# Ranks of the kinds of steps and the order of query tiles in the attention's schedule

### What does this kernel compute?

```python
s_c = einsum('bqhgd,bnhd->bhgqn', qg, kc);  p_c = masked_softmax(s_c, ...)      # compressed blocks
o_c = einsum('bhgqn,bnhd->bqhgd', p_c, vc)
_, idx = lax.top_k(score, min(N_SEL, ns))                                       # ranking of blocks
s_s = einsum('bqhgd,bhqnd->bhgqn', qg, k_sel); o_s = ...                        # selected blocks
s_w = einsum('bqhgd,bwhd->bhgqw', qg, kw);     o_w = ...                        # sliding window
o = gq[..., 0:1] * o_c + gq[..., 1:2] * o_s + gq[..., 2:3] * o_w
y = einsum('bte,ed->btd', concatenate([a_out, o * silu(b_gate)]), w_out)        # output projection
x = layer_norm(alpha * x + y)
```

### What was edited?

The scheduler's ranks change, the time that it leaves between two ranking steps falls from 1,000 to 200 ns, and query tile 3 comes after tiles 2, 1 and 0. No instruction is added or taken away.

```diff
-        UNITS = [(qt, gp, br) for qt in (3, 2, 1, 0, 4, 5, 6, 7) for gp in range(2) for br in (SELBR, WINB, CMPB)]
+        UNITS = [(qt, gp, br) for qt in (2, 1, 0, 3, 4, 5, 6, 7) for gp in range(2) for br in (SELBR, WINB, CMPB)]
...
-        RANK_LAG = 1000
+        RANK_LAG = 200
...
-        URGENT = {"PE": "SXTVY", "DVE": "PRMOQHXW", "ACT": "PXEW", "POOL": "CXAW"}
+        URGENT = {"PE": "SXYTV", "DVE": "RPMOXQHW", "ACT": "PEXW", "POOL": "CXAW"}
```

### What did one profiled run look like?

The page is one execution under the profiler, slowest core; times in us unless marked ns, Lnnn a source line. Parts: engine busy times, 40 slices in busy tenths (PEclk is TensorE's granted clock), DMA queues, the critical chain, the costliest instruction groups (busy, mean ns, idle before and its releaser), DMA issues.

```text
span 1160.6 us, 17849 instructions
## 1 busy us (share of the span) xinstructions
PE 1110.1 (96%) x7080; PEld 919.1 (79%) x7080; DVE 741.2 (64%) x1337; ACT 381.8 (33%) x812; POOL 369.4 (32%) x376
## 2 busy tenths in 40 slices
PE   7999999999999999989999989899999999999997
PEld 6888999999988755556655556688799999997884
DVE  3677889999983599656465536665655730258645
ACT  4202111123223566756456635401112121343000
POOL 4544620000003597654674454300012221317000
PEclk9999999999999999989999989999999999999999
DMA  7653512353220221140573063532131111142221
GB/s 247 229 164 112 182 37 56 88 174 110 52 42 1 69 70 55 40 143 2 197 245 105 1 219 109 151 121 73 42 112 37 54 36 34 28 145 91 109 91 46
DMA packets 85884, 113.67 MB, mean 98 GB/s; under 512 B 21952, under 2 KB 67144, under 8 KB 85727
## 3 DMA queue, kind: packets, MB, share of 16 engines
q1 hardware_dynamic: 71849, 69.51, 19.4%
q0 software_dynamic: 11776, 41.95, 10.5%
q10 hardware_dynamic: 2182, 1.16, 0.4%
HBM read 100.91 MB, written 16.64 MB: 101 GB/s over the span
## 4 chain that ended last, share of the span: by engine, by line
PE 83%; DVE 7%; POOL 3%; issue 3%; ACT 2%; DMA 1%; POOLq 0%; another core or an unknown queue 0%; SPq 0%; ACTq 0%; DVEq 0%
PE PS L697 25%; PE PS L1751 16%; PE PS L1930 15%; PE PS L1247 6%; PE PS L1261 6%; PE PS L1127 5%; PE PS L685 3%; PE PS L1165 2%; DVE ACC L557 1%; DVE XL L2104 1%; DMA XIN<-in_x_prompt 1%; PE PS L1910 1%; PE PS L1223 1%; PE PS L1171 1%; DVE GT L2099 1%
## 5 line engine op out<-in xcount | busy, mean ns | idle before, releaser
L604 DVE SCALAR_TENSOR_TENSOR Y<-U,SM,Y 128x1024 f32<-128x1024 f32 x120 | 147.9, 1293 | 0.3
L697 PE MATMUL PS<-XH,WH 128*128 128x352 f32 (+1 forms) x648 | 146.7, 331 | 0.0
L697 PE MATMUL PS<-XL,WH 128*128 128x352 f32 (+1 forms) x648 | 143.9, 326 | 0.0
L697 PE MATMUL PS<-XH,WL 128*128 128x352 f32 (+1 forms) x648 | 143.0, 325 | 0.0
L697 PEld LDWEIGHTS PS<-XH,WH 128*128 128x128 f32 (+1 forms) x648 | 107.7, 185 | 2.7
L697 PEld LDWEIGHTS PS<-XH,WL 128*128 128x128 f32 (+1 forms) x648 | 108.0, 185 | 1.4
L697 PEld LDWEIGHTS PS<-XL,WH 128*128 128x128 f32 (+1 forms) x648 | 107.8, 185 | 1.4
L2037 POOL TENSOR_TENSOR WL<-WRAW,WH 128x1024 fp32r<-128x1024 f32 x14 | 37.8, 2698 | 219.0 <-ACT WH L1982 219.0
L557 DVE SCALAR_TENSOR_TENSOR ACC<-PS,SM,ACC 128x508 f32<-128x508 f32 x124 | 86.9, 742 | 24.7 <-PE PS L685 21.2
L288 POOL TENSOR_TENSOR WL<-WRAW,WH 128x1024 fp32r<-128x1024 f32 x12 | 28.7, 2389 | 231.7 <-ACT WH L361 231.6
L1751 PE MATMUL PS<-WOH,XH 128*128 128x512 f32 (+1 forms) x288 | 92.2, 402 | 6.2 <-POOL WOL L1729 6.2
(11 more groups left out here) (319 smaller groups left out, 2069.6 us busy)
## 6 DMA issues: line engine op xcount, KB each, us to landing
WRAW<-in_w_in_even SPq DMA_DIRECT2D x16, 512.0 KB
WRAW<-in_w_in_odd SPq DMA_DIRECT2D x16, 512.0 KB, 3.9
TM<-in_state_win_kv SPq DMA_DIRECT2D x12, 512.0 KB
XIN<-in_x_prompt SPq DMA_DIRECT2D x8, 512.0 KB, 12.8
WRAW<-in_w_in_even SPq DMA_DIRECT2D x16, 256.0 KB
XR<-in_x_prompt SPq DMA_DIRECT2D x8, 512.0 KB, 3.5
layer_out<-R SPq DMA_DIRECT2D x8, 512.0 KB, 2.6
XR<-layer_out SPq DMA_DIRECT2D x8, 512.0 KB, 3.3
```

The source lines that it names most:

```text
L604: v.scalar_tensor_tensor(dst, src, CWT[:, i, t:t + 1], dst, ALU.mult, ALU.add).then_inc(s_cv, 1)
L697: ins = pe.matmul(PS[0:mcols, 3 * slot + c, 0:CH], w[:, slot, kk, 0:mcols], x[:, kk, c * CH:(c + 1) * CH], start=(kk == 0 and n == 0), sto ...
```

### How fast was the old version?

| | |
|---|---|
| median of 3 runs | 1163.05 us (1161.42 to 1163.34) |
| the profiled execution, its own time | 1162.3 us |
| its span | 1160.6 us |
| PE busy over the span | 1110.1 us, 96% |
| DVE, ACT, POOL busy | 64%, 33%, 32% |
| granted PE clock, mean | 0.987 |
| share of PE in the chain that ended last | 83% |

### What was expected?

PE was taken to bound this part, busy 347.83 of 370 us between 400 and 770 us. The sum 1163.05 + 5.8 + 1 - 4 gave 1165.9 us; the forecast was 1165.5 us, range 1156 to 1173 us.

### Did it help?

| | before | after |
|---|---|---|
| median of the timed runs | 1161.94 us (1159.37 to 1164.31, 26 runs) | 1166.50 us (1160.58 to 1170.48, 25 runs) |
| the profiled execution, its own time | 1162.3 us | 1162.6 us |
| its span | 1160.6 us | 1160.9 us |
| its mean granted clock | 0.987 | 0.986 |
| PE busy | 1110.1 us | 1108.2 us |

The account below looks back on a forecast made before the run.

Parts of the forecast that it names:

- the last values would end 5.8 us later: End of attention: both tiles' products come before the last turnings and values, which end about 5.8 us later; costs 5.8 us.
- PE would then idle for 9.9 us: Behind the last values: PE has nothing to do during the 9.9 us of splitting and weights, where it stood still 4.2.
- 1 us for the clock behind the longer gap: End of attention: perhaps 1 us of clock lost, on top of the 5.8 us.
- 4 us back for a better body: Outside the tail: 4 us of roughly 18 us of idle time saved by reciprocals first, shorter ranking and smaller first tile.
- The smaller first tile fills the pipeline sooner: Start of attention: the smaller first tile fills the pipeline sooner; one of three reasons for the 4 us, no own size.
- The shorter ranking lag lets the samples' chain begin earlier: Attention body: shorter ranking lets the samples' chain begin earlier; one of three reasons for the 4 us, no own size.
- Reciprocals first on DVE let POOL scale earlier: Attention body: reciprocals first on DVE let POOL scale earlier; one of three reasons for the 4 us, no own size.
- a body that would gain 12 us: Middle waits: earlier ranking and other order close them, with their clock loss, by 12 us, for 1158 us; faster chance 0.33.

### Why was the prediction right?

The main cause of the slowdown is the place of tile 1's output products. The scheduler now puts them ahead of the last turnings and values, so that nothing is left for PE in the 9.9 us in which the other engines split the attention's outputs and make the next weights. PE's wait there grew from 4.2 to 9.9 us. With this one block of 24 matmuls put back and all else left changed, the kernel went from 1.0032 to 0.9968 of before; with this block alone moved in the kernel before, it took 1.0042. The other parts of the change together gain 3.7 us against that; the whole measured 3.7 us slower.

Point by point:

- The prediction said that the last values would end 5.8 us later and that PE would then idle for 9.9 us. Right: the wait is 9.9 us in both kernels in which the block stands ahead, and 4.2 us in the changed kernel with the block put back. The block takes 5.8 us, the wait grew by 5.7. By ratios the move cost 4.9 us in the kernel before (3.2 to 6.8) and 7.5 us with all else changed (5.1 to 9.8), both with intervals that hold 5.7.
- It added 1 us for the clock behind the longer gap. No trace shows such a cost. The 96 matmuls behind the gap took 24.03 and 23.75 us in the two kernels that waited 9.9 us, and 23.75 to 24.75 us in five kernels that waited 4.2 us. The clock had fallen behind the short gap too: in the first 5 us of work it was 0.77 in the kernel before and 0.72 in the changed one.
- It gave 4 us back for a better body (the attention ahead of its last values). The size was right: with all changed but the products the kernel was 3.7 us faster than before (1.8 to 5.7). The size was an estimate without a count behind it, and the three reasons given for it don't bear it out, so that it came out is in part luck. "The smaller first tile fills the pipeline sooner" is the step that failed: the tile order alone was 9.5 us slower, and with everything changed but the products PE was busy for 74.56 us of the first 80 us of attention, before for 74.74. Only together with the new ranks and the lag was the tile order worth a gain, of 0.58%.
- "The shorter ranking lets the samples' chain begin earlier" names a true shift and the wrong cause for most of it. Turning the cached keys began at 465.5 us instead of 484.9. With the lag alone put back to 1,000 ns (products last, all else changed) it began at 472.0 us, so tiles and ranks bring most of it. Nor does the shift make the gain: with the old tiles, the new ranks and the short lag it began at 469.8 us, and that kernel was 3.0 us slower.
- "Reciprocals first on DVE let POOL scale earlier" isn't borne out either. In the first 80 us of attention POOL waited 12.8 us for reciprocals in the kernel before, 13.4 us in the changed one and 12.5 us with the products put back; with the new ranks and the lag alone it waited 18.6 us. Only with the small tiles first do the new ranks shorten this wait: from 18.6 to 16.5 us at the long lag and from 14.2 to 12.5 us at the short one.
- The terms add up to 1165.85 us and the forecast was given as 1165.5 us; measured were 1166.5 us. That it comes so close is partly chance. The sum starts from 1163.05 us, the median of three runs of the kernel before, whose median over 26 runs is 1161.94, so the start was 1.1 us too high, and the 1 us of clock wasn't there. In differences the sum has +2.8 us and the measurement +3.7 (2.4 to 5.0). The chance of 0.33 for a faster kernel rested on a body that would gain 12 us. No body tried gained more than 3.7.

That the parts don't add can be read from the runs: tiles alone cost 9.5 us, ranks and lag alone 3.0, and together they give 3.7 us. A change of ranks changes the fixed order of every engine from the first unit on, so the two edits aren't two terms of a sum. Which single inversions of the order make the tiles alone so slow wasn't isolated, and why the whole body gains stays open. The long waits for reciprocals were seen in the trace, not tested by themselves, and they are no measure of the loss: 18.6 us stand both in the kernel that lost 9.5 us and in the one that lost 3.0.

The profiled execution of the changed kernel shows almost no loss (span 1160.9 us against 1160.6). The timed runs of that kernel reach from 1160.58 to 1170.48 us, and in this execution the body was ahead by 5.5 us when the products began. The wait behind the last values can be read from one trace; the time of the body can't be at this size.

### What carries over to other kernels?

Before a schedule gives long independent work a higher rank, look at what follows the last dependent step: if other engines have a stretch of their own there (here 9.9 us), work that needs nothing is worth most behind it, not ahead. With both tiles' products behind (the old ranks of DVE and ACT, products last, the rest changed) PE waited there for only 0.6 us; what that is worth with the other changes in place wasn't measured. "Run what is ready" is only right while something else will be ready later. And where a list scheduler lays out fixed orders, test its parameters together and by ratios of many runs: parts of this change measured from +9.5 to -3.7 us, and the tile order, a loss by itself, was a gain in the company of the others.

### What did the runs show of the hardware?

The clock fell in gaps of PE and came back with work. Busy time by stretches of 5 us in the changed kernel, around the long gap:

```profile
730.00:735.00 5.00, 0.00 (x0) 0.00 (x0) 4.34 (x8) 4.47 (x9) 0.00 (x0) 0.76 0.78 223
735.00:740.00 5.00, 0.66 (x2) 0.56 (x3) 2.93 (x3) 3.06 (x3) 2.87 (x2) 0.50 1.03 252
740.00:745.00 5.00, 5.00 (x18) 3.96 (x17) 2.37 (x2) 1.71 (x2) 2.60 (x1) 0.72 1.10 248
745.00:750.00 5.00, 5.00 (x23) 4.09 (x22) 3.09 (x6) 2.94 (x4) 4.51 (x2) 1.00 0.19 41
```

PE did nothing from 729.4 to 739.3 us, was granted 0.50 (1.2 GHz) in all of 735 to 740 us, and 0.72 in the first 5 us of work. In the kernel before, with the shorter gap, the 5 us from 740 us had 0.77, so that the longer gap cost little or nothing beyond its own idleness. In the kernel with both products behind the last values, where PE stood still for 0.6 us, the clock was 1.00 from 730 to 765 us. The Trainium skill, "TensorE: Matmul & The Clock Gate", section "What's actually happening", has it that the throttled state is the default and that activity lifts it; the trace agrees, with 0.50 in the gap and 1.00 from 745 us.

Executions of the same program differed by as much as the effect that was looked for. Spans of the changed kernel went from 1158.8 us at a mean granted clock of 0.992 to 1168.7 us at 0.981, so much of its spread goes along with the clock. Not all does: six executions at 0.985 had spans of 1164.9 to 1166.5 us, seven at 0.986 spans of 1160.9 to 1162.5 us. What makes these 4 us stays open.

The Trainium skill, "Perfetto Trace Analysis", section "Optimization Strategies", advises to speed up the engines that keep the matmul engine waiting. The runs here show another way beside it: the chain of the other engines kept its 9.9 us in both, and the place of 5.8 us of PE's own work decided whether 4.2 or 9.9 us of it were waited for.
